# Normalized tokens turned in place and stored by GpSimd, nine weight chunks issued in a row, up chunks given back by halves

## The diff under test

The tokens are transposed back into `hA` itself: `h2t` becomes a view at the address of `hA`, [128, 8, 512], so that a token's row lies in eight runs of 512 bytes. ScalarE writes that shape, `pick` reads it. GpSimd, no longer SP, issues the four stores, each after its `h2tr`; in DRAM the layout is the same. Since `h2t` no longer lies under slot 2's `w2` chunk, `early(2, 2)` stands right behind `early(2, 0)`, and SP's waits for `h2_out` and `pick` 1 go. Since `h2t` now lies where `xs_`, `oneb` and `onep` are written, VectorE waits for all four stores ahead of `first_tokens(0)`. In the loop, chunk 0 of slots 0 and 1 is given back by a new semaphore, `wa_free`, raised by the last matmul that reads that chunk (k = 3, half-way through the up products). `ohs`, the 0/1 matrix, moves to the place of `WR` and `swk`, and its wait for the first dummy scatter goes; two loads share the semaphore `wv_in` (to 48) in place of `wr_in`.

```diff
-    h2t = at("h2t", 114688, [P, NCH, D])
+    h2t = at("h2t", 160960, [P, KD, S])
...
+    ohs = at("ohs", m0 - 2048, [P, NCH, EARLY * HALF])
...
-    ohs = at("ohs", m0 - 4096, [P, NCH, EARLY * HALF])
...
         early(2, 0)
-        for c in range(NCH):
-            job_read(sp, ("h2tr", c))
-            sp.dma_start(h2d[c * P:(c + 1) * P, :], h2t[:, c, :]).then_inc(h2_out, 16)
+        early(2, 2)
         job_full(sp, ("g2",))
         for q in range(2):
             sp.dma_start(gfr[q][:, :], gfin[:, q * S:q * S + S]).then_inc(const_in, 16)
-        sp.wait_ge(h2_out, 16 * NCH)
-        job_full(sp, ("pick", 1))
-        early(2, 2)
         sp.wait_ge(route_done, 3)
...
-                            sp.wait_ge(w13_free if j == SLOTS - 1 else h_full[0], i * SLOTS + j + 1)
+                            sp.wait_ge(w13_free if j == SLOTS - 1 else (wa_free, h_full[0])[k], i * SLOTS + j + 1)
...
+                    if h == 0 and k == 3 and c == 1:
+                        ins.then_inc(wa_free, 1)
...
-                    o = (s[1] * 4 + k) * P
...
-                        ins = mm(bk(b)[:, k * P:k * P + P], h2t[:, c, o:o + P], ohs[:, c, :], c == 0, c == NCH - 1)
+                        ins = mm(bk(b)[:, k * P:k * P + P], h2t[:, s[1] * 4 + k, c * P:c * P + P], ohs[:, c, :], c == 0, c == NCH - 1)
...
-                A(h2t[:, s[1], :], bk(b, 2), ACT.Copy, scale=rst[:, 1, s[1]:s[1] + 1]).then_inc(*t(empty[b], plan[s][1]))
+                A(h2t[:, :, s[1] * P:s[1] * P + P], bk(b, 2).rearrange("p (k n) -> p k n", k=KD), ACT.Copy, scale=rst[:, 1, s[1]:s[1] + 1]).then_inc(*t(empty[b], plan[s][1]))
...
-                v.wait_ge(y_out[0], 16)
...
                 for q in range(2):
                     job_full(v, ("pick", q))
+                v.wait_ge(h2_out, 16 * NCH)
                 first_tokens(0)
...
             g_.wait_ge(y_out[h], 16)
+        for c in range(NCH):
+            job_read(g_, ("h2tr", c))
+            g_.dma_start(h2d[c * P:c * P + P, :].rearrange("s (k n) -> s k n", k=KD), h2t[:, :, c * P:c * P + P]).then_inc(h2_out, 16)
         g_.wait_ge(slot_ready, 1)
```

More of the change, by code:

```diff
@@ L406, in build @@
     gfr = [at("gfr0", gf_at[0], [P, S]), at("gfr1", gf_at[1], [P, S])]
-    WR = at("WR", m0, [P, KD, NE]); m0 += 1024
     um = at("um", m0, [P, UM_N]); m0 += up(UM_N * 4)
@@ L410, in build @@
     vrow = at("vrow", 193728 + (C_MASK + S) * 4, [P, 2, NTAB])
+    WR = at("WR", m0, [P, KD, NE]); m0 += 1024
     swk = at("swk", m0, [P, KD, NE]); g16 = at("g16", m0, [P, 4, NCH, 16]); m0 += 1024
+    ohs = at("ohs", m0 - 2048, [P, NCH, EARLY * HALF])
     swv = at("swv", m0, [P, NE]); m0 += 128
@@ L480, in build @@
     wv_in, macc_ready, sum_ready = sem("wv_in"), sem("macc_ready"), sem("sum_ready")
-    wr_in = sem("wr_in")
+    wa_free = sem("wa_free")
     dve_c, act_c, pool_c = sem("dve_chain"), sem("act_chain"), sem("pool_chain")
@@ L614, in _ @@
                 job_full(sp, ("proj", MIX_ORDER[-1], 7))
-                sp.dma_start(WR[:, :, :], wrt).then_inc(wr_in, 16)
-                sp.dma_start(um[:, :], umap).then_inc(wr_in, 16)
+                sp.dma_start(WR[:, :, :], wrt).then_inc(wv_in, 16)
+                sp.dma_start(um[:, :], umap).then_inc(wv_in, 16)
                 sp.dma_start(H[:, :, :], xT).then_inc(x_in, 16)
@@ L1102, in _ @@
                         claim(pe, ("rtf",))
-                        pe.wait_ge(wr_in, 32)
+                        pe.wait_ge(wv_in, 48)
                     for j in range(k // 4 * 4, k + 1):
@@ L1910, in _ @@
                 if d == 1:
-                    v.wait_ge(wr_in, 32)
+                    v.wait_ge(wv_in, 48)
                     link(V_.tensor_reduce(fold_id[:, :], CT[:, C_ID:C_ID + P].rearrange("p (g n) -> p n g", g=P // NE), AX.X, ALU.add))
```

## What the kernel has to compute

```python
h2 = _modulate(_rmsnorm(x, norm2_w[layer]), mod[3][:, None], mod[4][:, None])
f = _moe(h2.reshape(-1, d), w_router, router_bias, moe_w1[layer], moe_w3[layer], moe_w2[layer])
x = x + mod[5][:, None] * f.reshape(b, s, d)
...
def expert_block(args):
    xb, e = args
    return (jax.nn.silu(xb @ w1[e]) * (xb @ w3[e])) @ w2[e]
```

## Baseline

| what | us |
|---|---|
| median of 3 runs | 1163.67 (1162.93 to 1165.16) |
| the profiled execution's own time | 1165.77 |
| span of the profiled execution, first to last instruction | 1163.9 |
| chain that ended last: TensorE, DMA, VectorE, ScalarE | 72%, 15%, 7%, 3% of the span |
| DMA issues of expert weights | 84 chunks, 2048 KB each |

### Profiler output for the unedited kernel

How to read it: one execution, slowest core, us unless ns; L and a number is a source line. 1 busy time by engine, 2 the same in 40 slices (tenths; PEclk the granted TensorE clock), 3 DMA queues, 4 the chain that set the end, 5 groups by cost and what they waited for, 6 DMA issues and landing times.

```text
span 1163.9 us, 16229 instructions
## 1 busy us (share of the span) xinstructions
PE 1097.6 (94%) x5691; PEld 703.1 (60%) x5691; DVE 562.4 (48%) x1011; ACT 318.0 (27%) x539; POOL 177.7 (15%) x255
## 2 busy tenths in 40 slices
PE   6999999989999999999999998999999899978995
PEld 4788888868667777778888777333333233322333
DVE  5776787744676778766564546211111111111214
ACT  4542322243344544342433242100000000000003
POOL 0000110000110323345000100221212112211220
PEclk9999999999999999999999998999999999999998
DMA  9423855720111222223132498899999999999965
GB/s 381 191 95 123 290 181 190 254 90 19 55 55 55 73 73 73 91 85 131 57 109 93 177 374 324 359 421 424 423 425 423 426 427 426 423 426 428 426 292 223
DMA packets 41981, 279.68 MB, mean 240 GB/s; under 512 B 7802, under 2 KB 8186, under 8 KB 30016
## 3 DMA queue, kind: packets, MB, share of 16 engines
q1 hardware_dynamic: 34496, 265.07, 57.1%
q0 software_dynamic: 7424, 13.80, 3.4%
HBM read 274.23 MB, written 13.40 MB: 247 GB/s over the span
## 4 chain that ended last, share of the span: by engine, by line
PE 72%; DMA 15%; DVE 7%; ACT 3%; issue 2%; SPq 0%; DVEq 0%; POOLq 0%; POOL 0%; ACTq 0%
PE psum L701 69%; DMA ering<-in_wb 8%; DMA ering<-in_wa 2%; DMA ada<-in_adaw 2%; PE psum L717 1%; DVE ring_lo L1536 1%; DVE amx L1807 1%; DVE sc L1796 1%; ACT ring_hi L1233 1%; PE psum L1041 1%; DMA xr<-token_rows,tabt 1%; DMA xr<-token_rows,idx 1%; DMA WV<-in_wv 1%; PE psum L739 1%; DMA expert_rows<-ysb,idx 0%
## 5 line engine op out<-in xcount | busy, mean ns | idle before, releaser
L701 PE MATMUL psum<-ering,xs 128*64 128x512 f32 x1056 | 237.0, 599 | 20.3 <-DMA ering<-in_wb 11.3
L701 PE MATMUL psum<-Hhi,ring_hi 128*128 128x512 f32 x472 | 188.3, 399 | 0.1
L701 PE MATMUL psum<-Hlo,ring_hi 128*128 128x512 f32 x472 | 185.4, 393 | 0.2 <-DVE Hlo L1536 0.2
L701 PE MATMUL psum<-Hhi,ring_lo 128*128 128x512 f32 x472 | 183.2, 390 | 0.0
L701 PEld LDWEIGHTS psum<-ering,xs 128*64 128x64 f32 x1056 | 73.2, 137 | 162.1 <-issue 134.6
L1536 DVE TENSOR_TENSOR ring_lo<-ring,ring_hi 128x1024 fp32r<-128x1024 f32 x87 | 107.8, 1239 | 109.8 <-ACT ring_hi L1233 108.6
L1536 DVE TENSOR_TENSOR sg<-sg,psum 128x256 f32<-128x256 f32 x66 | 27.8, 421 | 231.9 <-ACT sg L1233 230.8
L701 PE MATMUL psum<-ering,at 128*64 128x512 f32 x528 | 119.4, 597 | 2.4 <-ACT at L1233 1.1
L1233 ACT ACTIVATE ring_hi<-ring 128x1024 fp32r<-128x1024 f32 x87 | 92.4, 1062 | 74.0 <-DMA ring<-in_stream 40.9
L701 PEld LDWEIGHTS psum<-Hhi,ring_hi 128*128 128x128 f32 x472 | 88.7, 188 | 22.8 <-issue 3.2
L701 PEld LDWEIGHTS psum<-Hhi,ring_lo 128*128 128x128 f32 x472 | 88.5, 188 | 19.7
(11 more groups left out here) (350 smaller groups left out, 1457.7 us busy)
## 6 DMA issues: line engine op xcount, KB each, us to landing
ering<-in_w SPq DMA_DIRECT2D x28, 2048.0 KB, 20.5
ering<-in_wb SPq DMA_DIRECT2D x28, 2048.0 KB, 26.0
ering<-in_wa SPq DMA_DIRECT2D x28, 2048.0 KB, 21.6
ring<-in_stream SPq DMA_DIRECT2D x87, 512.0 KB, 4.3
ada_ring<-in_stream SPq DMA_DIRECT2D x32, 512.0 KB, 3.7
ada<-in_adaw SPq DMA_DIRECT2D x4, 2048.0 KB, 10.8
Am<-decay_rows POOLq DMA_DIRECT2D x8, 512.0 KB, 4.4
gat<-expert_rows SPq DMA_DIRECT2D x4, 1024.0 KB, 8.0
```

The costliest lines, as they stand in the source:

```text
L701: return nc.tensor.matmul(out, lhsT, rhs, start=start, stop=stop)
```

## Expected

From 746 us the weight stream was taken to set the time. Terms 0 + 0 + 5.3 (VectorE's wait) + 1.5 (clock) = 6.8 us, added to the median 1163.67, gave 1170.5 us, range 1163.0 to 1176.0.

## On the chip

Slower: a run takes 0.71% more time than it did.

The kernel after takes 1172.14 us in the median of 4 runs (1171.46 to 1173.32), the kernel before 1164.34 (1162.93 to 1165.16): a ratio of 1.0071 [1.0058, 1.0085]. By the medians that is 7.8 us more, by the ratio 8.3. The forecast was 6.8 us more. The profiled executions took 1171.46 and 1165.77 us.

A forecast was written before the change was run, and what follows sets the result against it.

The forecast's parts named there:

- The ninth chunk: In SP's queue, the ninth early chunk leaves near 703 us instead of 725.08; worth 0.
- The halves: In the loop, chunk 0 of unit 3 leaves 3.5 us earlier, but SP still stands before chunk 2; worth 0.
- VectorE's wait: Ahead of first_tokens(0), VectorE waits for the stores from 724.05 to 729.4 us: 5.3 us (4.7 to 5.9).
- the share of the stores beside weights: In the DMA queues beside weights, stores get 46 GB/s, by a GpSimd scatter's row; landing in time needs 161.
- the page's ceiling of 64 descriptors: In the DMA queues, 32 KB store turns against 16 KB weight rows would give stores two thirds, making VectorE's wait free.
- The clock: On TensorE, after about 7 us idle, up0 starts at half clock and loses 1.5 us (0 to 3).
- The sum: The end moves with the start of the unbroken weight stream: 0 + 0 + 5.3 + 1.5 = 6.8 us more.
- the signs that it named: Around 724 to 752 us: stores landing at 729 or 730, chunk 2 of unit 3 at 751 to 752, among others.
- GpSimd's issue: On GpSimd, issuing the four stores takes 7 to 12.5 us, hidden since it has nothing else until the table.
- In time: Rival at VectorE's wait: stores land by 724.05 us at 161 GB/s or more, time unchanged at 1163.7; chance 0.20.
- Trickle: Rival at the stores: 512-byte runs go slowly, complete at 740.7 us, giving 1181.9, or 1175.5 at half rate; chance 0.10.
- The holes close: Rival in the weight stream: chunks fill three holes between 723 and 746 us, winning 6.0 us, 1157.7; chance 0.09.

The follow-up runs named there:

- e1: The changed kernel with the ninth chunk sent behind the four stores, as in the kernel before: 1165.33 us, 1.0009 of the kernel before.
- e3: The changed kernel without the halves, chunk 0 given back by the end of the up products as before: 1172.47 us, 1.0064 of the kernel before.
- e9: The kernel before with halves and, for units 3 to 5 alone, weight chunks issued in the order their slots come free: 1160.70 us, 0.9968.
- e11: As e9, the kernel before with the order of release for units 3 to 5, but without halves: 1161.91 us, 0.9983 of the kernel before.
- e2: The changed kernel with six added identity matmuls, output unread, ahead of unit 0's first up products: 1170.81 us, 1.0056 of the kernel before.
- e5: The changed kernel with unit 0's first tokens in their own buffer and VectorE's wait for the stores one operation later: 1169.61 us, 1.0044 of before.
- e4: e1 with SP issuing chunks 0 and 1 of units 3 and 4 ahead of chunk 2 of both: 1164.45 us, 0.9999 of the kernel before.
- e7: The kernel before with halves and, throughout, each unit's up chunks issued ahead of the previous unit's w2 chunk: 1166.98 us, 1.0018.
- e10: e1 with the order of release for units 3 to 5 alone, then the old order: 1160.48 us, 0.9967 of the kernel before.

## Afterwards

### Why the prediction was right

**The ninth chunk, 0.** Right for itself: its slot needed it no earlier, and e1, which sends it at 722.76 us, is not clear of before: 1.0009 [0.9998, 1.0021]. All of its effect is on the stores.

**The halves, 0.** Right: e3 leaves them out and changes nothing. The reason holds too: SP stands before chunk 2. e9 and e11 show it from the other side, since the halves gain something once SP doesn't.

**VectorE's wait, 5.3 us (4.7 to 5.9).** Measured 4.95, and 5.8 in e3's profile, where the stage is the same; for the reason given, one more chunk among the bytes that must pass before the stores are complete. e1 shows the cause: without that chunk ahead of them the wait is 1.0 us, which is what the prediction's sum starts from (725.05 less 724.05). So the chunk accounts for 4.0 to 4.8 us, where 4.95 were put on it; that the whole wait in after also reads 4.95 is chance. Of the prediction's way there, the share of the stores beside weights was too low, 46 GB/s from the row of a scatter against 80; it didn't decide, since 161 were needed. Here the two queues moved packet for packet, 39 to 42 from 712 to 714 us. The Trainium skill, page "DMA: Bandwidth & Descriptors", section "Queues, rings and completion order", says that an engine changes between queues at whole packets, and in that the trace agrees. The estimate that the prediction drew from the page's ceiling of 64 descriptors, two thirds of the stream for the stores, is refuted: their packets were of 4 KB, not 32.

**The clock, 1.5 us (0 to 3).** Right in the mechanism, and its size is the least certain term. After's profile has 2.56 us, since the clock stayed at 0.50 for six us, as at 1144 us, and not for three, as at 714 us, which the prediction went by. But e3's profile, the same stage after a pause of 7.62 us, has `up0` at 8.90 us, so 1.8 more than 7.09. e2, which keeps the clock up, agrees with that: its up products end 1.9 us earlier than e3's after an equally late start. So it was between 1.8 and 2.6 us in these executions. Wait and clock together are 4.95 + 2.56 = 7.5 us in after's profile and 5.8 + 1.8 = 7.6 in e3's. The sum of 6.8 was short of that by some 0.8 us: in after's profile the clock was put 1.1 too low and the wait 0.35 too high, in e3's both were too low.

**The sum.** Its rule, that the end moves with the start of the unbroken stream, here SP's issue of chunk 2 of unit 3, holds to within 1.6 us in this order of issue: from that issue to the end of the span pass 418.9 us in before, 418.8 in after, 420.1 in e1, 418.5 in e2, 419.5 in e3 and 419.6 in e5. The forecast of 1170.5 us is 1.6 us below the 1172.14 measured; 0.7 of that is before's median, 1163.67 when the forecast was made and 1164.34 beside after. Of the signs that it named, the stores' landing (727.19 us) and the issue of chunk 2 of unit 3 (750.70) come close to where it put them, 729 to 730 and 751 to 752, once the 1.8 us of the earlier stage are added: 729.0 and 752.5. The DMA share fell somewhat earlier than it said: 0.68 from 723 to 727 us, where it was to stay near 1 to 727 (725 without the 1.8 us).

**GpSimd's issue, 7 to 12.5 us for four, hidden.** Hidden it was, but a store took 0.86 us, so four took 3.4. After's rows of the tile `token_rows`, the second over the gathers too:

```profile
L2238 POOL DMA_DIRECT2D token_rows<-h2t x4: 847/860/922, 705.8 to 709.6; - x4
...
DMA to landing us min/median/max: 2.2/8.3/17.5
```

**The rivals.** *In time*: no; the stores had 80 GB/s from 710 to 720 us where 161 were needed. *Trickle*: no; e1 shows them at 350 GB/s. *The holes close*: not by this change, as argued. That an earlier gate before chunk 2 would be needed was half of the truth: what closes them is another order of issue, and with the halves it brought 3.2 to 3.4 of the 6.0 us that were put on it. e4 and e7 show why it isn't found at once.

### What to carry to other kernels

When a transfer changes its queue or its place, add up the bytes that will be under way before it completes, and ask who waits for its count now; here one chunk sent 24 us earlier cost 7 us, through a wait on an engine that has nothing to do with weights. Giving a buffer back earlier is worth nothing while the in-order issuer stands before another wait; the order of issue has to follow the order of release, but only as far as no chunk that is needed sooner falls behind one that is needed later. And a pause of some us on TensorE can cost more than itself: 6.76 us of it were followed here by 2.56 us of slower matmuls.

### What was unexpected in the hardware

**Packets.** Turned in place, a token's row lies in eight runs of 512 bytes. The page counts 41981 packets, 30016 of them under 8 KB, in before as in after, and the stores' packets held 4 KB (0.17 MB in 42 from 712 to 714 us): the runs were gathered, and cost nothing that these runs show. Issuing 1024 runs took GpSimd 0.86 us, hardly more than 256.

**The clock.** `up0` took 9.65 us after a pause of 6.76 us (after), 8.90 after 7.62 (e3) and 8.78 after 2.82 (e1); 7.09 after 1.83 (before), 1.91 (e5, e10) and 3.78 (e2, behind 5.32 us of added matmuls), yet 8.78 after 1.91 us in e9's profile:

```profile
723.18 8.78 PE L705 MATMUL psum<-ering,xs 128*64 128x512 f32 x32 [1.91 <-DVE xs L1542]
```

So the length of the pause alone doesn't say what follows it, and what does these runs leave open.
